# Stick-breaking attention over the prompt: triangular sums as two products of split operands, masks as one-record products, and a new order of the steps

**Profile.** The page is one execution under the profiler, slowest core; times in us unless marked ns, Lnnn a source line. Parts: engine busy times, 40 slices in busy tenths (PEclk is TensorE's granted clock), DMA queues, the critical chain, the costliest instruction groups (busy, mean ns, idle before and its releaser), DMA issues. The chain is left out here.

```text
span 4301.5 us, 62485 instructions
## 1 busy us (share of the span) xinstructions
PE 3871.5 (90%) x22579; PEld 3250.4 (76%) x22579; DVE 1815.2 (42%) x3743; ACT 1411.1 (33%) x3007; POOL 1011.5 (24%) x1192
## 2 busy tenths in 40 slices
PE   6999998999998984284769979799999999999998
PEld 6999996443436873284446658699999999999998
DVE  2211002555555665554326644443343443433533
ACT  2311113666664452121215532223223223222222
POOL 2111001444441000131114410051150240330310
PEclk9999998999999997555869999899999999999999
DMA  4654443010002333451649955545555546546433
GB/s 166 219 183 162 167 156 126 6 35 5 8 3 79 104 115 110 122 167 29 180 142 359 366 171 176 163 130 171 183 160 183 175 146 208 158 151 221 131 118 110
DMA packets 457305, 619.63 MB, mean 144 GB/s; under 512 B 43701, under 2 KB 352566, under 8 KB 454230
## 3 DMA queue, kind: packets, MB, share of 16 engines
q1 hardware_dynamic: 415406, 481.52, 35.3%
q0 software_dynamic: 24064, 75.82, 5.1%
q10 hardware_dynamic: 17578, 58.81, 4.2%
HBM read 508.96 MB, written 157.20 MB: 155 GB/s over the span
## 5 line engine op out<-in xcount | busy, mean ns | idle before, releaser
L3061 PE MATMUL p_PS<-p_HI,p_WUH 128*128 128x424 f32 (+1 forms) x1280 | 457.7, 358 | 16.0 <-DVE p_WUL L2997 16.0
L3063 PE MATMUL p_PS<-p_HI,p_WUL 128*128 128x424 f32 (+1 forms) x1280 | 454.9, 355 | 0.0
L3062 PE MATMUL p_PS<-p_LO,p_WUH 128*128 128x424 f32 (+1 forms) x1280 | 453.6, 354 | 0.0
L3062 PE MATMUL p_PS<-p_UL,p_WDH 128*128 128x424 f32 (+1 forms) x1280 | 452.9, 354 | 0.0
L3061 PE MATMUL p_PS<-p_UH,p_WDH 128*128 128x424 f32 (+1 forms) x1280 | 452.7, 354 | 0.0
L3063 PE MATMUL p_PS<-p_UH,p_WDL 128*128 128x424 f32 (+1 forms) x1280 | 452.4, 353 | 0.0
L374 PE MATMUL p_PP<-p_WH,p_HH 128*128 128x384 f32 (+1 forms) x1224 | 414.1, 338 | 27.5 <-DVE p_WL L305 27.5
L3007 DVE TENSOR_TENSOR p_WDL<-p_WD,p_WDH 128x512 fp32r<-128x512 f32 x320 | 221.9, 696 | 454.3 <-ACT p_WDH L2940 454.3
L375 PE MATMUL p_PP<-p_WL,p_HH 128*128 128x384 f32 (+1 forms) x1224 | 406.8, 332 | 0.0
L376 PE MATMUL p_PP<-p_WH,p_HL 128*128 128x384 f32 (+1 forms) x1224 | 406.5, 332 | 0.0
L2885 POOL CAST p_WUH<-p_WU 128x1024 fp32r<-128x1024 f32 x160 | 169.1, 1057 | 932.1 <-PE p_PS L3063 535.6
(11 more groups left out here) (427 smaller groups left out, 7228.2 us busy)
## 6 DMA issues: line engine op xcount, KB each, us to landing
p_WU<-in_w_up SPq DMA_DIRECT2D x160, 512.0 KB, 4.1
p_WD<-in_w_down SPq DMA_DIRECT2D x320, 256.0 KB, 2.9
sc_KP<-in_cache_sb_k SPq DMA_DIRECT2D x256, 192.0 KB, 5.2
sc_VP<-in_cache_sb_v POOLq DMA_DIRECT2D x256, 192.0 KB, 5.7
pb_X<-scratch_nat SPq DMA_DIRECT2D x48, 576.0 KB, 3.6
out_s_wk<-in_cache_win_k ACTq DMA_DIRECT2D x64, 382.5 KB
out_s_wv<-in_cache_win_v ACTq DMA_DIRECT2D x64, 382.5 KB
p_HH<-scratch_xh SPq DMA_DIRECT2D x34, 512.0 KB, 4.5
```

The source lines that it names most:

```text
L3061: pe.matmul(out, hi, rhi, start=first, stop=False)
L3062: pe.matmul(out, hi, rlo, start=False, stop=False)
L3063: return pe.matmul(out, lo, rhi, start=False, stop=last)
```

**Old kernel.**

| what | value |
|---|---|
| time, median of 3 runs | 4299.44 us (4294.29 to 4300.84) |
| the profiled execution's own time / its span | 4303.01 us / 4301.5 us |
| TensorE busy in the span | 3871.5 us (90%) |
| this stage, in the span | 713 to 1309 us: 596.00 us |
| in it: TensorE, ScalarE, VectorE, GpSimd busy | 595.34, 383.79, 317.13, 271.56 us |
| granted TensorE clock in it | 0.99 |
| wait for the first K at the stage's start | 19.9 us |
| start of one 512-column product of L595 (last record) to the start of L599 behind it, 1249.79 and 1250.65 | 0.86 us for two records |
| busy with the triangular product L595 / the column sum L599 | 220.7 / 190.0 us |

**Task.**

```python
def stick_breaking(q, k, v, b_sb, q_pos, k_pos):
    scale = q.shape[-1] ** -0.5
    z = jnp.einsum('bthe,bshe->bhts', q, k) * scale + b_sb.astype(jnp.float32)[None, :, None, None]
    mask = k_pos[None, :] < q_pos[:, None]
    log_stay = jnp.where(mask, jax.nn.log_sigmoid(-z), 0.0)
    later = lax.cumsum(log_stay, axis=3, reverse=True) - log_stay
    a = jnp.where(mask, jnp.exp(jax.nn.log_sigmoid(z) + later), 0.0)
    return jnp.einsum('bhts,bshe->bthe', a, v)
```

**Modification.** The triangular sum no longer reads L in fp32. A high part LH is rounded from L into fp32r, on ScalarE for head 0 and on GpSimd for head 1; VectorE subtracts it to get the low part LL; TensorE adds ntri x LH and ntri x LL. The mask product takes fp32r operands. TensorE now goes values(s-2), logits(s+2), exponents(s). ScalarE goes weights(s-1), exp_log(s+2) of head 0, high(s+1), exp_log(s+2) of head 1. VectorE goes low(s), bound(s+2), softplus(s+1). The number of banks stays at six. Below, the diff without the declarations of tiles and semaphores.

```diff
...
                                pattern=[[1, P]], channel_multiplier=-1)
             pool.affine_select(out=ntri[:, :], in_=ntri[:, :], compare_op=ALU.is_ge, fill=0.0, base=0,
                                pattern=[[-1, P]], channel_multiplier=1).then_inc(consts, 1)
+            pool.wait_ge(consts, 2)
+            pool.tensor_copy(ident_r[:, :], ident[:, :])
+            pool.tensor_copy(mask_r[:, :], mask[:, :])
+            pool.tensor_copy(ntri_r[:, :], ntri[:, :]).then_inc(consts, 1)
+
+            def high(s):
+                u, a = 2 * s + 1, steps[s][3]
+                pool.wait_ge(l_ok, u + 1)
+                if s >= 2:
+                    pool.wait_ge(arg_ok, u - 3)
+                pool.tensor_copy(LH[u % 4][:, a:CH], L[u % 4][:, a:CH]).then_inc(lp_ok, 1)
 
             def carry(s, h):
 
...
                 ins.then_inc(s_ok, 1)
 
             for s in range(N):
+                high(s)
                 for h in range(2):
                     carry(s, h)
 
...
                 act.wait_ge(yc_ok, n + 1)
                 act.dma_start(S["yT"][g + 5:g + 6, :, c * CH:(c + 1) * CH].rearrange("a p t -> p (a t)"), YS[n % 2][:, :]).then_inc(y_out[n % 2], 16)
 
-            for s in range(-1, N):
-                for h in range(2):
-                    if s < 0:
-                        exp_log(s + 1, h)
-                for h in range(2):
-                    if s + 1 < N and s >= 0:
-                        exp_log(s + 1, h)
-                if s >= 0:
+            def high(s):
+                u, a = 2 * s, steps[s][3]
+                act.wait_ge(l_ok, u + 1)
+                if s >= 2:
+                    act.wait_ge(arg_ok, u - 3)
+                act.activation(LH[u % 4][:, a:CH], L[u % 4][:, a:CH], ACT.Copy).then_inc(la_ok, 1)
+
+            for s in range(-2, N + 1):
+                if s >= 1:
                     for h in range(2):
-                        weights(s, h)
-                    if s - 2 in last:
-                        store(last.index(s - 2))
+                        weights(s - 1, h)
+                if s + 2 < N:
+                    exp_log(s + 2, 0)
+                if 0 <= s + 1 < N:
+                    high(s + 1)
+                if s + 2 < N:
+                    exp_log(s + 2, 1)
+                if s - 6 in last:
+                    store(last.index(s - 6))
             store(len(last) - 1)
             for i in range(2):
                 act.wait_ge(y_out[i], 16 * len(last) // 2)
...
                 u = 2 * s + h
                 dve.wait_ge(sp_ok, u + 1)
                 if s >= 2:
-                    dve.wait_ge(arg_ok, u - 3)
                     dve.wait_ge(s_ok, u - 3)
+                    dve.wait_ge(ll_ok, u - 3)
                 dve.scalar_tensor_tensor(out=L[u % 4][:, a:CH], in0=ZP[u % NB_][:, a:CH], scalar=bsb[:, 2 * g + h:2 * g + h + 1],
                                          in1=E[u % 4][:, a:CH], op0=ALU.add, op1=ALU.max).then_inc(l_ok, 1)
+
+            def low(s, h):
+                u, a = 2 * s + h, steps[s][3]
+                dve.wait_ge(lp_ok if h else la_ok, s + 1)
+                if s >= 2:
+                    dve.wait_ge(arg_ok, u - 3)
+                dve.tensor_tensor(LL[u % 4][:, a:CH], L[u % 4][:, a:CH], LH[u % 4][:, a:CH].bitcast(F32), ALU.subtract).then_inc(ll_ok, 1)
 
             def output(n):
                 dve.wait_ge(av_ok, last[n] + 1)
...
                 dve.tensor_copy(YS[n % 2][:, :], YP[n % 2][:, :]).then_inc(yc_ok, 1)
 
             scaled(0)
-            for s in range(N):
-                for h in range(2):
-                    bound(s, h)
-                if steps[s][1:3] == (2, 0) and steps[s][0] < 2:
-                    scaled(steps[s][0] + 1)
-                for h in range(2):
-                    softplus(s, h)
-                if s - 3 in last:
-                    output(last.index(s - 3))
+            for s in range(-2, N):
+                if s >= 0:
+                    for h in range(2):
+                        low(s, h)
+                if s + 2 < N:
+                    for h in range(2):
+                        bound(s + 2, h)
+                    g, c, k, a = steps[s + 2]
+                    if (c, k) == (2, 0) and g < 2:
+                        scaled(g + 1)
+                if 0 <= s + 1 < N:
+                    for h in range(2):
+                        softplus(s + 1, h)
+                if s - 4 in last:
+                    output(last.index(s - 4))
             output(len(last) - 1)
 
         @block.tensor
         def _(pe):
-            pe.wait_ge(consts, 2)
+            pe.wait_ge(consts, 3)
 
             def logits(s):
 
...
                     ins = pe.matmul(ZP[(2 * s + h) % NB_][:, a:CH], K[i][d, key:key + P], QS[i][d, c * CH + a:(c + 1) * CH], start=True, stop=True)
                 if k < 4:
                     for h in range(2):
-                        ins = pe.matmul(ZP[(2 * s + h) % NB_][:, a:a + P], ident[:, :], mask[:, :], start=False, stop=True, skip_group_check=True)
+                        ins = pe.matmul(ZP[(2 * s + h) % NB_][:, a:a + P], ident_r[:, :], mask_r[:, :], start=False, stop=True, skip_group_check=True)
                 ins.then_inc(z_ok, 1)
 
             def exponents(s):
                 g, c, k, a = steps[s]
                 for h in range(2):
                     u = 2 * s + h
-                    pe.wait_ge(l_ok, u + 1)
-                    ins = pe.matmul(ZP[u % NB_][:, a:CH], ntri[:, :], L[u % 4][:, a:CH], start=False, stop=True, skip_group_check=True)
+                    pe.wait_ge(lp_ok if h else la_ok, s + 1)
+                    pe.matmul(ZP[u % NB_][:, a:CH], ntri_r[:, :], LH[u % 4][:, a:CH], start=False, stop=True, skip_group_check=True)
+                    pe.wait_ge(ll_ok, u + 1)
+                    ins = pe.matmul(ZP[u % NB_][:, a:CH], ntri_r[:, :], LL[u % 4][:, a:CH], start=False, stop=True, skip_group_check=True)
                     if k > 0:
                         b = a + P if k < 4 else a
                         pe.wait_ge(s_ok, u - 1)
...
                                     stop=(s in last), skip_group_check=True)
                 ins.then_inc(av_ok, 1)
 
-            for s in range(LEAD):
+            for s in range(2):
                 logits(s)
             for s in range(N):
+                if s >= 2:
+                    values(s - 2)
+                if s + 2 < N:
+                    logits(s + 2)
                 exponents(s)
-                if s:
-                    values(s - 1)
-                if s + LEAD < N:
-                    logits(s + LEAD)
+            values(N - 2)
             values(N - 1)
 
 
...
```

More of the change, by code:

```diff
@@ L395, in stick_prompt_phase @@
     last = [s for s in range(N) if steps[s][2] == 4 * steps[s][1] + 3]
-    LEAD, NB_ = 2, 6
+    NB_ = 6
     with ExitStack() as ctx:
@@ L404, in stick_prompt_phase @@
         L = [m.sb(f"L{i}", [P, CH]) for i in range(4)]
+        LH = [m.sb(f"LH{i}", [P, CH], F32R) for i in range(4)]
+        LL = [m.sb(f"LL{i}", [P, CH], F32R) for i in range(4)]
         T = [m.sb(f"T{i}", [P, CH]) for i in range(4)]
@@ L411, in stick_prompt_phase @@
         ntri = m.sb("ntri", [P, P])
+        ident_r, mask_r, ntri_r = (m.sb(x, [P, P], F32R) for x in ("ident_r", "mask_r", "ntri_r"))
         nones = m.sb("nones", [P, P])
@@ L426, in stick_prompt_phase @@
         l_ok = m.sem("l_ok")
+        la_ok = m.sem("la_ok")
+        lp_ok = m.sem("lp_ok")
+        ll_ok = m.sem("ll_ok")
         s_ok = m.sem("s_ok")
```

**Estimate beforehand.** TensorE bounded the stage before; after, a once-per-step ring of 6.5 us against 5.70 was to bound it. Wide steps +70, narrow +60, clock +5: about 135 us slower, 4435 us, range 4390 to 4490.

**Effect.** Change in run time: +2.9%.

The change made the kernel slower: 4421.61 us (median of 4 runs, 4420.57 to 4430.72) against 4300.14 us before (4294.29 to 4304.17), a ratio of 1.0289 (95% interval 1.0276 to 1.0301), or +121 us.

The account below looks back on a forecast made before the run.

Parts of the forecast that it names:

- TensorE's saving: In the changed stage, cheaper triangular products save TensorE 0.87 us a step over both heads; masks give a little more.
- a ring: logits(s+3) wait for weights(s), behind exp_log(s+2), which needs logits(s+2); closes once per step, 6.5 us against 5.70.
- The rival: Ring shorter than read, TensorE stays the bound: 84 x 0.87 us and some 25 us off, 4200 us; chance of faster 0.07.
- about 4.8: TensorE's own need in a full-width step after the change, in us, down from 5.70.
- The full step: Full-width step from logits to logits: 1.18 + 0.78 + 2.38 + 0.63 + 0.2 + 1.25 + 0.11 = 6.5 us.
- the 0.2 us: In ScalarE's part of the chain, the rounding copy waits some 0.2 us more for the softplus, now behind both boundings.
- +70 us in 84 full-width (wide) steps: Full-width steps of the stage each grow by 0.83 us: 84 x 0.83 = +70 us.
- +60 in 36 narrow ones: Narrower steps: instructions shrink but hand-offs do not, so an estimated 1.7 us more each, +60 us.
- +5 for the clock: TensorE's granted clock sags a little in its new gaps and may add 5 us.
- 84 x 5.70: Time of the full-width steps before the change: 84 of the 120 steps at 5.70 us each.
- The 97 us: Time of the 36 narrower steps before the change: 596 - 20 - 84 x 5.70 = 97 us.
- still fit: ScalarE's one and VectorE's two added instructions per step stay, by their sums, under TensorE's about 4.8 us.

**Why the prediction was right, and which of its terms were off.**

**The cause was right.** The prediction said that TensorE's saving would be lost, because the new order closes a ring once per step. Six PSUM banks hold three steps (a step has one bank for each of two heads); the logits of step s+3 need the bank of step s, which ScalarE frees with weights(s); ScalarE now does that only behind the exponentials and logarithms of step s+2, and those need the logits of step s+2. This is the main cause of the 121 us. In the trace after, a steady step of 6.30 us is exactly this chain: 1.18 us from the logits to the bounding, 0.79 to the first exponential, 3.03 for the exponentials and logarithms with ScalarE's rounding copy among them, 1.25 for the weights and 0.05 to the next logits. Before, a step took 5.70 us, and TensorE's work filled it. Three runs show it. With nothing but weights(s) moved ahead of the second head's exponential, the kernel took 4325.12 us, 96 us less. With ScalarE's copy made twice it took 4479.76 us, 58 us more, although ScalarE is idle 2.02 us in each step. With the new order and the old arithmetic it took 4384.27 us, so 83 of the 121 us come with the order without any added work. Most of the rest is read, not shown by itself, as the copy on ScalarE, which lengthens the chain, and the lower clock.

**The rival was wrong here.** The prediction gave 4200 us for the case that TensorE stays the bound. Its own part of a full step did shrink from 5.70 us to 4.99 (6.30 less the wait of 1.31; about 4.8 was forecast), but TensorE waited 145.8 us for the weights alone between 740 and 1400 us, and its share of busy time in the stage fell to 560 of 717 us.

**The full step: 6.5 us predicted, 6.30 measured.** The term that was off is the 0.2 us that the rounding copy was to wait for the softplus, which now stands behind both boundings. There was no such wait: the softplus of head 0 starts 1.32 us after the boundings start and takes some 0.70 us, half of the record of two (1402.20 + 0.70 = 1402.90), and ScalarE starts the copy at 1402.98, on the heel of its logarithm. The other terms of the chain came out to a few hundredths.

**The split between wide and narrow steps was off, and the total came out near by luck in part.** Forecast were +70 us in 84 full-width (wide) steps, 0.83 each, +60 in 36 narrow ones, 1.7 each, and +5 for the clock; the distances between logits show +82.0 in 82 wide steps, 1.00 each, and +35.5 in 33 narrow ones, 1.08 each. The step that failed is "84 x 5.70", which took every wide step as a steady one (the sixth of a chunk and later). Before, the first two wide steps of a chunk took only 4.44 and 5.06 us, since TensorE still had narrow products to make in them, so the mean of the wide steps was 5.46 us (447.7 us over 82). Those first two had more to lose, 2.0 us each (94.3 us before, 134.3 after, over 20 of them), while a steady one lost 0.60. The 1.7 us of a narrow step were an estimate without a row behind it, and too high. The 97 us that the prediction gave the 36 narrow steps were too few, as 33 of them took 123.5: some 15 us by taking 84 x 5.70, and 20 us by taking off the wait for the first K, which is no part of the 596 us. That sum did not enter the forecast. The first five steps of each chunk together lost 75.5 us, the steady ones 42.0. One error filled the other, so that the total came out within 14 us.

**The clock: 5 us predicted, without a row behind it, some 14 measured.** At and just behind a chunk's start, with little work in the narrow steps and waits of mostly 2.15 us ahead of the first wide logits and up to 3.15 us ahead of the second (and in five places 1.9 us a step or two later), the granted clock often falls to the lower level (1.2 GHz), and wide logits take 2.08 us for 1.13. A step of the kernel after in which this shows:

```profile
1276.39 2.08 PE L622 MATMUL pc_ZP<-pc_QS,pc_K 64*128 64x512 f32 x4 [2.05 <-ACT pc_T L519]
...
1278.52 1.41 DVE L564 TENSOR_SCALAR pc_E<-pc_ZP,pc_bsb 128x512 f32<-128x512 f32 x2 [2.31 <-PE pc_ZP L622]
```

The bounding comes 2.13 us behind the logits instead of 1.18, and since both lie in the closed chain, the step is 7.03 us. In 21 wide steps the logits took 1.46 to 2.08 us. With products of zeros put into TensorE's gap, 7 such were left (1.54 to 2.08 us), and the wide steps took 13.8 us less; the narrow steps took 17.5 us more, and the kernel as a whole 4430.48 us, 9 more. The 14 us are of one profiled execution each, and the one after was the longest of four by 9 us, so the clock's part may be smaller in the others.

**What the prediction passed over.** It said that the added work of ScalarE and VectorE would "still fit" by their sums, under TensorE's 4.8 us. VectorE's did not: its records of a steady step after come to 5.24 us (boundings 1.41, softplus 1.40, subtractions 0.69 and 1.74). With the new arithmetic in the old order, without the ring, the kernel took 4322.94 us, still 23 us more than before, and a steady step 5.63 us. VectorE's subtraction reads two tiles of SBUF. It took 0.69 us for head 0, but 1.43 to 1.75 us for head 1 beside GpSimd's running sum, and there it stands ahead of the bounding and of TensorE's second product. In the old order that closes a chain of its own once per step: product with the low part (L less its rounded copy), next logits 2.30 us later, bounding 1.18, subtraction of head 1 0.66, next product with the low part 1.48, 5.62 us in all. Without the low part, so with neither the subtraction nor its product, a steady step took 4.44 us and the kernel 4197.64 us. The Trainium skill (GPSIMD Engine Reference, Specifications) says that GpSimd shares its SBUF interfaces with VectorE and names VectorE's instructions with two SBUF inputs as a case of contention. By that rule, the traces agree: GpSimd's rounding copy of 512 columns took 0.61 us without the subtraction and 1.13 us with it, its pair of sums 2.51 and 2.94 us. So in neither of the two other orders that were run did the new arithmetic gain on the kernel before (4325.12 and 4322.94 us); in the order of the change this second limit was hidden behind the ring.

**What to carry to other kernels.**

When steps go round through a ring of buffers, write down for each buffer who frees it, what stands ahead of that instruction in its engine's program, and whether that needs the buffer's next user: a chain that closes once per step sets a floor for the step, however idle its engines are, and moving one call in one engine's program can be worth more than halving a product. Count the steps that are not yet steady separately, by their measured distances, since a shorter step has less work to hide the chain behind. And a sum of busy times does not say that added work fits: it can close a chain of its own, and instructions of VectorE and GpSimd that meet can take twice their time, as the subtraction here did (0.69 us with no sum of GpSimd beside it, 1.43 to 1.75 with one).

**What the runs showed of the hardware.**

- A triangular product of 512 columns took 0.86 us of TensorE in fp32 (two records) and 0.23 us in fp32r (the product with the low part starts at 1401.10 us, the next instruction at 1401.33 in the trace after); the two that replace it come to 0.46 us.
- VectorE's subtraction of two SBUF tiles of 512 columns and GpSimd slow each other: on VectorE 0.69 us became 1.43 to 1.75 beside a sum; on GpSimd the copy's 0.61 us became 1.00 to 1.13, and the pair of sums' 2.51 us 2.94, and 3.42 where both subtractions fell beside it (ScalarE's copy made twice).
- In the kernel after, the clock granted to TensorE was 1.00 over stretches of 20 us with steady steps alone, with 1.31 us of waiting in every 6.30 (1373 to 1393 us), and lower over most that held a chunk's narrow or first wide steps (0.79 in 793 to 813 us, 0.70 in 1213 to 1233 us). No wait of TensorE for the weights in the stage was longer than 3.2 us.
